# Layer 1 attention in eight units of two query tiles and one block, with bias and mask added by TensorE

**Profiler page.** How to read it: one execution, slowest core, us unless ns; L and a number is a source line. 1 busy time by engine, 2 the same in 40 slices (tenths; PEclk the granted TensorE clock), 3 DMA queues, 4 the chain that set the end, 5 groups by cost and what they waited for, 6 DMA issues and landing times.

```text
span 977.8 us, 16306 instructions; the slowest of 8 cores (964.4 to 977.8 us)
## 1 busy us (share of the span) xinstructions
PE 882.6 (90%) x6406; PEld 814.7 (83%) x6406; DVE 721.6 (74%) x1169; ACT 460.1 (47%) x848; POOL 131.8 (13%) x130
## 2 busy tenths in 40 slices
PE   3399989999999899998989999999987878999896
PEld 2278978888899898988979999999876447999896
DVE  2874556888668867877678888897488528899864
ACT  2363442222312132343556666645375436998762
POOL 0000000000000000000044444300120001355400
PEclk9699999999999999999989999999798558999999
DMA  8997463443288859777717767699234005688770
GB/s 242 339 295 178 139 205 108 156 144 111 90 257 275 280 204 289 233 227 231 258 50 236 238 230 236 218 303 322 87 109 150 22 1 173 189 265 259 241 250 27
DMA packets 58773, 192.35 MB, mean 197 GB/s; under 512 B 6086, under 2 KB 13640, under 8 KB 58441
## 3 DMA queue, kind: packets, MB, share of 16 engines
q1 hardware_dynamic: 49712, 177.67, 55.9%
q10 hardware_dynamic: 8985, 13.64, 5.1%
HBM read 187.56 MB, written 3.73 MB: 196 GB/s over the span
## 4 chain that ended last, share of the span: by engine, by line
PE 51%; DVE 26%; DMA 9%; issue 6%; ACT 5%; POOL 1%; SPq 1%; ACTq 0%; DVEq 0%; POOLq 0%
PE ps L446 13%; PE ps L448 13%; PE ps L447 13%; DVE w_split L1317 10%; DMA raw<-in_stream 6%; ACT w_split L938 3%; DVE raw L1300 3%; PE ps L452 2%; PE ps L453 2%; PE ps L895 2%; DMA raw_first<-in_stream 2%; PE ps L838 1%; DVE raw_first L1300 1%; DVE conv L1743 1%; PE ps L706 1%
## 5 line engine op out<-in xcount | busy, mean ns | idle before, releaser
L1317 DVE TENSOR_TENSOR w_split<-raw,w_split 128x1024 fp32r<-128x1024 f32 x224 | 275.3, 1233 | 85.3 <-ACT w_split L938 81.5
L938 ACT ACTIVATE w_split<-raw 128x1024 fp32r<-128x1024 f32 x224 | 234.4, 1052 | 137.0 <-DMA raw<-in_stream 86.3
L446 PE MATMUL ps<-tokens,w_split 128*128 128x260 f32 (+1 forms) x448 | 146.3, 327 | 18.5 <-DVE tokens L1375 11.7
L448 PE MATMUL ps<-tokens,w_split 128*128 128x260 f32 (+1 forms) x448 | 143.2, 320 | 0.0
L447 PE MATMUL ps<-tokens,w_split 128*128 128x260 f32 (+1 forms) x448 | 142.6, 318 | 0.0
L1300 DVE SCALAR_TENSOR_TENSOR raw<-raw,c_row 128x1024 f32<-128x1024 f32 x96 | 119.2, 1252 | 19.8 <-DMA raw<-in_stream 19.5
L446 PE MATMUL ps<-h_layer,w_split 128*128 128x260 f32 x384 | 110.2, 287 | 5.8 <-POOL h_layer L1900 5.8
L446 PEld LDWEIGHTS ps<-tokens,w_split 128*128 128x128 f32 x448 | 86.5, 193 | 28.6 <-issue 10.5
L447 PE MATMUL ps<-h_layer,w_split 128*128 128x260 f32 x384 | 109.3, 285 | 0.0
L448 PE MATMUL ps<-h_layer,w_split 128*128 128x260 f32 x384 | 109.2, 284 | 0.0
L1863 POOL TENSOR_TENSOR small<-small 65x4 f32<-65x4 f32 (+2 forms) x13 | 13.0, 1001 | 698.9 <-DVE small L1339 347.0
(11 more groups left out here) (219 smaller groups left out, 2025.7 us busy)
## 6 DMA issues: line engine op xcount, KB each, us to landing
raw<-in_stream SPq DMA_DIRECT2D x312, 512.0 KB, 4.9
raw_first<-in_stream SPq DMA_DIRECT2D x16, 512.0 KB, 17.6
raw<-in_xt SPq DMA_DIRECT2D x8, 512.0 KB, 5.3
x_keys<-in_x ACTq DMA_DIRECT2D x2, 1528.0 KB, 15.3
gs_dram<-spare ACTq DMA_DIRECT2D x16, 130.0 KB, 3.6
silu_g<-gs_dram ACTq DMA_DIRECT2D x1, 2080.0 KB, 8.9
x_keys<-in_x SPq DMA_DIRECT2D x1, 1040.0 KB, 15.4
qtab<-in_qtab ACTq DMA_DIRECT2D x1, 1040.0 KB, 8.9
```

The source lines that it names most:

```text
L446: pe.matmul(o, wh, xh, start=first, stop=False)
L448: return pe.matmul(o, wl, xh, start=False, stop=last)
L938: act.activation(w_r[:, m % NW, 0, :], landed(act, PLACE[m]), ACT.Copy).then_inc(w_hi, 1)
L1317: v.tensor_tensor(w_r[:, m % NW, 1, :], landed(v, PLACE[m]), w_r[:, m % NW, 0, :].bitcast(F32), ALU.subtract).then_inc(raw_used, 1)
```

**Old kernel.**

| what | value |
|---|---|
| median of 3 runs | 982.99 us |
| the profiled execution | 979.81 us, span 977.8 us on the slowest core |
| spans of the 8 cores | 964.4 to 977.8 us |
| TensorE, VectorE, ScalarE busy | 90%, 74%, 47% of the span |
| mean granted clock, slowest core | 0.94 of full |
| query stage, attention | about 725 to 748 us, 748 to 799.4 us |
| output projection begins | 799.4 us |
| score products (L838), whole kernel | 16.4 us busy |
| TensorE busy, 780 to 799.5 us | 12.59 us |

**Task.**

```python
def swa_sink_attention(h, w_q, w_o, sinks, k_band, v_band, bias, mask):
    q = (h @ w_q).reshape(B, NB, BLOCK, SWA_KV_HEADS, SWA_GROUP, SWA_HEAD_DIM)
    s = jnp.einsum('bnqhgd,bnkhd->bnhgqk', q, k_band).astype(jnp.float32) * (SWA_HEAD_DIM ** -0.5)
    s = s + bias[None, None]
    s = jnp.where(mask[None, :, None, None], s, -jnp.inf)
    sink = sinks.astype(jnp.float32).reshape(SWA_KV_HEADS, SWA_GROUP)[None, None, :, :, None, None]
    m = jnp.maximum(jnp.max(s, axis=-1, keepdims=True), sink)
    e = jnp.exp(s - m)
    p = e / (jnp.sum(e, axis=-1, keepdims=True) + jnp.exp(sink - m))
    o = jnp.einsum('bnhgqk,bnkhd->bnqhgd', p.astype(v_band.dtype), v_band)
    return o.reshape(B, S, SWA_HEADS * SWA_HEAD_DIM) @ w_o
```

**Patch.**

- The attention works in 8 units: one block of queries, two query tiles, so four heads of which two lie in rows 0 to 63 and two in rows 64 to 127.
- Bias and mask enter PSUM by one product per bank with a 0/1 matrix `pick` (67 rows used, 128 columns) as stationary operand; the score products add to it. The stationary queries are read 128 columns wide, 63 of them not of this block's head. VectorE's masked bias and its addition are gone.
- The maximum and the exponentials read PSUM.
- Division is folded into the turning: a product with a diagonal of reciprocals in place of a transpose.
- The scores of units 0 and 1 are made behind query weights 3 and 4; 12 of the 64 steps of the output projection (tiles 0 to 2, first four k) are made ahead of the last sum, in banks 4 to 6.
- `soft` and the statistics have four buffers instead of two, of half the size.

Of each function that is replaced whole, the diff leaves out most removed lines; its old body stands above.

```diff
+        pick = view("pick", s_at, 11448 + QH * KB, 2 * P).rearrange("p (b c) -> p b c", b=2)
...
-        qT = view("q_own", s_at, 7184, KT * OWN).rearrange("p (k c) -> p k c", k=KT)
-        vtok = view("v_tokens", s_at, 8224, 2 * 512).rearrange("p (j b c) -> p j b c", j=2, b=2)
-        pT = view("probs_turned", s_at, 9248, 2 * 4 * W).rearrange("p (q j b c) -> p q j b c", q=2, j=2, b=2)
+        q_wide = view("q_own", s_at, 7184, KT * OWN + 64)
+        qT = q_wide[:, 0:KT * OWN].rearrange("p (k c) -> p k c", k=KT)
+        vtok = view("v_tokens", s_at, 8288, 2 * 512).rearrange("p (j b c) -> p j b c", j=2, b=2)
+        pT = view("probs_turned", s_at, 9312, 2 * 2 * W).rearrange("p (q j c) -> p q j c", q=2, j=2)
+        rden = view("root_den", s_at, 10352, 2 * W).rearrange("p (q c) -> p q c", q=2)
...
-            def scores(g):
-                t, rows = g // 2, slice(HD * (g % 2), HD * (g % 2) + HD)
-                if g == 0:
-                    pe.wait_ge(q1_out, GQ)
+            def scores(u):
+                t, b = u // 4, u % 2
+                first = GQ * t + 2 * (u // 2 % 2)
+                pe.wait_ge(q1_out, min(KT, first + 2 + b))
+                if u == 0:
                     pe.wait_ge(v_tok, 2)
-                elif g == 1:
...
+                    pe.wait_ge(pad_set, 1)
+                    pe.wait_ge(bias_in, 32)
+                    pe.wait_ge(pick_in, 16)
+                if u > 1:
+                    pe.wait_ge(sc_exp, u - 1)
+                for n in range(2):
+                    pe.matmul(bank(score_at(u) + n)[:, 0:2 * KB], pick[0:QB + 2, b],
+                              unit_rows(bias[0:QB + 2], u)[:, n].rearrange("p r c -> p (r c)"), start=True, stop=False)
+                for r in range(2):
+                    for n in range(2):
+                        rows = slice(HD * n, HD * n + HD)
+                        at = OWN * (first + r) + QB * b
+                        last = pe.matmul(bank(score_at(u) + n)[:, KB * r:KB * r + KB], q_wide[rows, at:at + P],
+                                         KTt[rows, t, K_AT[b]:K_AT[b] + KB], start=False, stop=(r == 1))
                 last.then_inc(sc_done, 1)
...
-                if i == 5:
-                    scores(0)
+                if i in (3, 4):
+                    scores(i - 3)
...
-            def probs_turned(g):
...
+            def probs_turned(u):
+                pe.wait_ge(sc_prob, u + 1)
+                if u == 0:
+                    pe.wait_ge(q1_out, 6)
+                else:
+                    pe.wait_ge(pt_out, 2 * u)
+                for j in range(2):
+                    wide = P if j == 0 else KB - P
+                    for r in range(GQ):
+                        at = KB * r + P * j
+                        last = pe.matmul(bank(j)[0:wide, QB * r:QB * r + QB], st[0:QB, u % 4, at:at + wide],
+                                         rden[0:QB, u % 2, QB * r:QB * r + QB], start=True, stop=True)
                 last.then_inc(pt_done, 1)
-            def weighted(g):
...
+            def weighted(u):
+                t, b = u // 4, u % 2
+                pe.wait_ge(pt_out, 2 * u + 2)
+                if u < 2:
+                    pe.wait_ge(q1_out, 7 + u)
+                else:
+                    pe.wait_ge(pv_lo, u - 1)
+                for j in range(2):
+                    rows = P if j == 0 else KB - P
+                    for n in range(2):
+                        last = pe.matmul(bank(2 + u % 2)[HD * n:HD * n + HD, 0:OWN],
+                                         vtok[0:rows, j, b, P * t + HD * n:P * t + HD * n + HD],
+                                         pT[0:rows, u % 2, j, OWN * n:OWN * n + OWN], start=(j == 0), stop=(j == 1))
                 last.then_inc(pv_done, 1)
-            scores(1)
...
+            def out_product(d, k):
+                wh, wl = wo_split[d]
+                return two(bank(WO_BANK[d])[:, 0:2 * OWN], wh[:, k, :], wl[:, k, :],
+                           o1[:, k].rearrange("p i c -> p (i c)"), k == 0, k == KT - 1)
+            wo_split = {}
+            for u in range(2 * KVH):
+                if u + 2 < 2 * KVH:
+                    scores(u + 2)
+                probs_turned(u)
+                if u > 0:
+                    weighted(u - 1)
+                if u == 6:
+                    pe.wait_ge(pv_lo, 4)
+                    pe.wait_ge(sc_exp, 7)
+                    for d in range(2):
+                        wo_split[d] = w_ready(N_WO + d)
+                        for k in range(GQ):
+                            out_product(d, k)
+            wo_split[2] = w_ready(N_WO + 2)
+            pe.wait_ge(sc_exp, 8)
+            for k in range(GQ):
+                out_product(2, k)
+            weighted(2 * KVH - 1)
             for d in range(KT):
-                wh, wl = w_ready(N_WO + d)
+                if d > 2:
+                    wo_split[d] = w_ready(N_WO + d)
                 if d == 0:
-                    pe.wait_ge(pv_lo, KVH)
-                    pe.wait_ge(sc_out, KVH)
-                if d >= 4:
-                    pe.wait_ge(y_out, KT * 2 + d - 3)
-                for k in range(KT):
+                    pe.wait_ge(pv_lo, 2 * KVH)
+                for k in range(GQ if d < 3 else 0, KT):
                     if d == KT - 1 and k == 5:
                         folded_sums(2)
-                    last = two(bank(d % 4)[:, 0:2 * OWN], wh[:, k, :], wl[:, k, :],
...
+            def exponentials(u):
+                act.wait_ge(sc_max, u + 1)
+                if u >= 4:
+                    act.wait_ge(pt_done, u - 3)
+                for r in range(GQ):
+                    act.activation(st[0:QB, u % 4, KB * r:KB * r + KB],
+                                   bank(score_at(u) + r // 2)[0:QB, KB * (r % 2):KB * (r % 2) + KB],
+                                   ACT.Exp, bias=stat[0:QB, u % 4, 1, r:r + 1],
+                                   accum_out=stat[0:QB, u % 4, 2, r:r + 1])
...
-            def exponentials(g):
...
+            def probs_out(u):
+                act.wait_ge(pt_done, u + 1)
+                if u > 1:
+                    act.wait_ge(pv_done, u - 1)
                 for j in range(2):
                     rows = slice(0, P if j == 0 else KB - P)
-                    act.activation(pT[rows, g % 2, j], two_banks(4 + j, 2)[rows], ACT.Copy).then_inc(pt_out, 1)
...
+                    act.activation(pT[rows, u % 2, j], bank(j)[rows, 0:W], ACT.Copy).then_inc(pt_out, 1)
+            def attended_hi(u):
+                act.wait_ge(pv_done, u + 1)
+                act.activation(attended(u, 0), weighted_bank(u), ACT.Copy).then_inc(pv_hi, 1)
+            exponentials(1)
             feed(N_WO + 2)
-            exponentials(1)
...
+            for u in range(2 * KVH):
+                if 0 < u and u + 1 < 2 * KVH:
+                    exponentials(u + 1)
+                probs_out(u)
+                if u > 0:
+                    attended_hi(u - 1)
+            attended_hi(2 * KVH - 1)
...
-            def bias_masked(g):
...
+            def soft_in(u):
+                v.wait_ge(sc_done, u + 1)
+                if u >= 4:
+                    v.wait_ge(sc_prob, u - 3)
+                m, nm, ds = stat[0:QB, u % 4, 0, :], stat[0:QB, u % 4, 1, :], stat[0:QB, u % 4, 3, :]
+                ns = unit_heads(nsink[0:QB], u)
+                m2, nm2, ds2 = (x.rearrange("p (n r) -> p n r", n=2) for x in (m, nm, ds))
+                scored = bank(score_at(u), 2)[0:QB].rearrange("p (n x) -> p n x", n=2)[:, :, 0:2 * KB]
+                link(v.tensor_reduce(m2, scored.rearrange("p n (r c) -> p n r c", r=2), AX.X, ALU.max, negate=True))
+                link(v.tensor_tensor(nm2, m2, ns, ALU.min))
+                v.tensor_tensor(ds2, nm2, ns, ALU.subtract).then_inc(sc_max, 1)
+            def soft_out(u):
+                den = stat[0:QB, u % 4, 0, :]
+                v.wait_ge(sc_exp, u + 1)
+                link(v.tensor_tensor(den, stat[0:QB, u % 4, 2, :], stat[0:QB, u % 4, 3, :], ALU.add))
                 link(v.reciprocal(den, den))
-                v.tensor_tensor(s, s, den.unsqueeze(2).to_broadcast([QB, 2 * GQ, KB]), ALU.mult).then_inc(sc_prob, 1)
...
+                if u > 1:
+                    v.wait_ge(pt_done, u - 1)
+                v.tensor_tensor(rden[0:QB, u % 2].rearrange("p (r c) -> p r c", r=GQ),
+                                ident[0:QB, 0:QB].unsqueeze(1).to_broadcast([QB, GQ, QB]),
+                                den.unsqueeze(2).to_broadcast([QB, GQ, QB]), ALU.mult).then_inc(sc_prob, 1)
+            def attended_lo(u):
+                v.wait_ge(pv_hi, u + 1)
+                v.tensor_tensor(attended(u, 1), weighted_bank(u), attended(u, 0).bitcast(F32),
+                                ALU.subtract).then_inc(pv_lo, 1)
             v.wait_ge(sink_in, 16)
             link(v.tensor_scalar(nsink, nsink, -1.0, None, ALU.mult))
-            v.wait_ge(bias_in, 16)
-            v.wait_ge(kmask_in, 16)
```

(156 more changed lines are left out.)

**After the run.** New time over old: 1.017, so slower.

The changed kernel takes 999.59 us (median of 4 runs, 996.30 to 1004.94), the kernel before 982.20 us beside it: a ratio of 1.017, 95% interval 1.0116 to 1.0224. It is slower by about 17 us.

What follows compares the result with a forecast made beforehand. TensorE and its clock were taken to bound the attention; with the clock returning, the stretch loses 13 us and half-done output products save about 2 more: 983 less 15 is 968 us, range 958 to 984.

Steps and rivals of the forecast that it cites:

- The clock drops once at the head and returns: Attention units: TensorE's clock falls once at the start, then comes back; the stretch takes about 38 us, 13 less.
- The way to the other side: Attention: clock stays at half, heads overlap partly, stretch about 60 us, kernel 990 us; chance of slower 0.13.
- The bias product makes a unit's scores as long as a group's: Unit's scores with bias: 2.8 us at full clock, 5.4 at half; 2.1 and 4.0 if paired heads overlap.
- Paired heads overlap.: Paired heads in the array: scores fall to 2.1 and 4.0 us, weighted sum to 0.55 and 1.1.
- Turning takes 1 us at full, 2 at half clock.: Turning in each unit: 8 two-pass products, about 1 us at full clock and 2 at half.
- The sum at full clock, a stretch 13 us shorter and 2 us more from half-done output products.: Whole kernel: attention stretch 13 us less, half-done output products about 2 us more, 983 less 15 is 968 us.
- About 4 us at the head and 2 at the tail are exposed.: Attention's ends: about 4 us uncovered at the head, first exponentials with their table, and 2 at the tail.
- ScalarE and VectorE now run under TensorE: Attention units: ScalarE needs some 3.1 us a unit, VectorE less, both hidden under TensorE.
- the query stage: Query weights: dropping VectorE's masked bias, 1.8 us for each of four, pays for the second unit's scores, little else.

Runs made afterwards that it cites:

- the filler at the head: Changed kernel plus 30 products that nobody reads, in TensorE's wait for the first exponentials; 974.52 us in one run (before 981.64).

**Why the prediction was wrong.**

The main cause of the measured time: the change gave TensorE more work in a stretch that runs at half clock, and the clock did not come back in it. TensorE's clock was 0.50 for 51 us of the attention before the change and stayed at 0.50 for some 57.5 us after it, through all but the end of the eight units (a unit is four heads of one block of queries). In these stretches TensorE was busy 39.33 us before and 56.05 us after. The stage from the last query product to the end of the output projection went from 72.8 to 85.4 us. Two experiments took the two halves of this apart. With the bias product left out (the product with a 0/1 matrix that adds bias and mask), still at half clock, a unit took 5.60 instead of 8.46 us and the stage 67.2 us. With 30 useless dense products in the 3.6 us wait ahead of the units, the clock stayed at 1.00, the same units took 4.58 us each and the stage 61.3 us.

- **"The clock drops once at the head and returns, since stationary operands fill 128 columns and TensorE hardly pauses."** This step failed. The drop came as said, at the end of a wait of 3.58 us for the first exponentials and ScalarE's table, but the clock did not return: TensorE was busy 17.00 of 17 us and then 32.55 of 34 us at 0.50. What did bring it back within the units was the bias product contracted over 128 rows instead of 67, same duration, with which the stage took 64.6 us. In the changed kernel it came back only at the end, after 3.6 us of dense products of 128 rows by 128 columns from the output projection. The columns made no difference to keeping the clock: with 65 in place of 128, and the clock kept over the head, the stage was 60.9 us against 61.3. The Trainium skill, page "TensorE: Matmul & The Clock Gate", section "What's actually happening", says that sustained busy time brings the full clock. The trace of the changed kernel contradicts that as a sufficient condition, with its 57.5 us at half clock. The same page of the Trainium skill says that an idle engine falls back to the half clock, and the trace agrees at the head here.
- **The way to the other side, "the clock stays at half, heads overlap only partly, 990 us".** This is what happened, and it got too small a chance. The trace before had pointed to it: 0.50 in a stretch in which TensorE was busy 15.83 of 19 us, so being busy for most of the time had not brought the clock back there. Its 990 us were too few, as the stage grew by 12.6 us and not by some 7; the turning below, 0.82 us dearer than priced in each of the eight units, alone is 6.6 us.
- **"The bias product makes a unit's scores as long as a group's, some 2.1 us at full and 4.0 us at half clock."** Right in kind, and a little low: 2.86 + 1.58 = 4.44 us at half. Without the bias product the kernel took 974.89 us, with the filler at the head 974.52 us, the kernel before 981.64 us. So two things had to come together, the half clock and the added work; undoing either makes the kernel faster than before.
- **"Paired heads overlap."** Right: four score products took 1.58 us at half clock, eight unpaired ones 5.38 before, so 1.7 times as fast. The Trainium skill, page "TensorE: Matmul & The Clock Gate", section "Part 3: Packing small matmuls — row/col tiling", says that products in different row groups run at once; the trace agrees in kind, with the two of a pair starting 0.007 us apart, and the gain over the four products is less than two.
- **"Turning takes 1 us at full, 2 at half clock."** Mis-sized: 2.82 us at half, 1.55 at full clock. An ordinary product with a diagonal of 65 columns shows as two instructions where a transpose was one, and eight of them took longer than the 16 transposes before (2.00 us).
- **The sum at full clock, a stretch 13 us shorter and 2 us more from half-done output products.** Too much: taken off the stage's 72.8 us this makes 57.8 us, and with the clock kept over the head the stage took 61.3 us. A unit was 4.58 us and not 3.7, mostly for the turning, and the clock fell once more at the tail, for 3.4 to 6.8 us. So even if the clock had returned at once, the forecast would have been some 3.5 us too low by this stage. The 2 us of the output products were not measured by themselves.
- **"About 4 us at the head and 2 at the tail are exposed."** Right: TensorE waited 3.58 us at the head and 1.45 + 0.71 us at the tail.
- **"ScalarE and VectorE now run under TensorE", and the query stage.** Right: ScalarE waited 5.42 of each 8.46 us for TensorE. The query stage fell from 21.9 to 20.7 us with two units' scores in it; that the masked bias taken from VectorE paid for them was not tested by itself.

The two stages explain 11.4 of the 17.4 us. The rest is a wider spread between the cores of the few executions, and stays open.

**What to carry to other kernels.**

A stretch's granted clock depended here on what ran before it and on what ran in it: read it from the windows, and don't expect busy time to raise it when the same kernel shows a busy stretch at half clock. Two things are worth trying where a wait costs the full clock. One is to contract the products behind it over all rows where the further rows can be zeros: here the product took no longer for it (2.90 against 2.93 us), and the stage fell from 85.4 to 64.6 us. The other is to keep dense work back for the wait itself; only useless products were tried here, and they gave 61.3 us. Before moving an addition from VectorE to TensorE, price its columns at the clock that the stretch really gets: here the bias product took 2.86 us a unit on the engine that set the pace, and 18.2 us of the stage.

**What the runs showed of the hardware.**

- The clock has a memory. The same units ran 27 us at 1.00 when they began at 1.00, and some 50 us at 0.50 when they began at 0.50, in both cases with TensorE nearly always busy.
- Contracting over 128 rows instead of 67, 61 of them zeros, brought the clock back some 3.3 us after the drop on five of the eight cores, some 10.2 us on two and some 20.4 us on one (stretches at 0.50 by the windows of each core), with the same instructions on each. With 67 rows it came back on none of the eight before the output products that were put ahead of the last unit.
- Adding 110 products that nobody reads made the kernel about 18 us faster than without them (981.32 against 999.59 us).
